# Dealing the selected rows of the last stage over its 128 expert tiles: another count per tile

## The chip, the cores and the metric

One core of one Trainium2 chip runs the whole program. The metric is the device time of one execution in microseconds (us); smaller is better. TensorE (PE) multiplies matrices into PSUM, PEld is its weight load, VectorE (DVE) and ScalarE (ACT) work elementwise, GpSimd (POOL) issues the gathers by index, SyncE (SP) issues the other loads.

## What is computed

A decoder layer of 512 tokens and 1024 channels: a time-mixing half and an attention half, an output projection, and then the expert layer, the only stage that the change touches. Each token has 8 heads with 16 experts each, out of 16384; an expert is one row of `u_tab` and one of `v_tab`, 1024 floats (4 KB) each.

```
def eval_block(args):
    xc, ec, gc = args
    u = u_tab[ec]
    act = jax.nn.gelu(jnp.einsum('cd,chkd->chk', xc, u), approximate=False)
    return jnp.einsum('chk,chkd->cd', act * gc, v_tab[ec])
```

Behind it stand a residual addition and a last RMS norm.

## The kernel before

**Two ways for the experts.** The first three tiles of 128 tokens (384 tokens, `TD`) go through all experts densely: the 16384 experts are 128 expert tiles of 128. For each, the first layer is `hidden` = gelu(x u), 24 matmuls of 384 columns (three passes of split operands over 8 slices of the channels); it is multiplied by a matrix of gates that is zero where a token did not choose the expert, and the second layer (`outputs`, 18 matmuls of 512 columns) adds into six PSUM banks. The fourth token tile (`GT`) fetches only what it chose: 128 selected rows per token, each fetched for the 128 tokens at once by an indirect DMA of 512 KB. Row i takes two steps: `dot(i)` multiplies the fetched u rows with the tokens (DVE), and `combine(k)` adds the fetched v rows, weighted, to `h` (DVE), with k = i − `LAG`, LAG = 24. There are so 128 + 24 = 152 steps; the first 24 have only a dot, the last 24 only a combine.

**The stage's main loop** runs over n = 0..127 expert tiles. The first `NLATE` = 64 of them compute their first layer here; the other 64 had it computed in earlier stages and stored (`hidden_ahead`), and load it. In the order of each engine, tile n holds:

- PE: `hidden` of tile n (only n < 64), then `outputs(n - 1)`. `outputs(n)` waits for `v_lo` (L2302) and `a_lo` (L2305) of n; `hidden` of tile n + 1 waits for its `u_lo` (L2238).
- DVE: `u_lo` for tile n + 1 (n < 64), the dots of this tile's steps (L2256), the gate product (L2298), `v_lo`, `a_lo`, and last the combines of its steps (L2269).
- ACT: the gelu of tile n (L2203), the high halves `u_hi` (L2129), `v_hi` (L2210) and `a_hi` (L2212).
- SP: loads of the dense u and v tiles (512 KB each), of gates (768 KB for four tiles) and of stored first layers (192 KB).
- POOL: one list, u row i (L2110), then v row i − 24 (L2119), and so on, in order. Each table has three buffers (`GB` = 3): u row i waits until dot i − 3 is done, v row k until combine k − 3 is. So POOL's u row i + 1 stands behind v row i − 24.

**What sets the order.** `steps_before(n)` says how many steps are done before tile n; tile n takes the steps from there to `steps_before(n + 1)`. Before: one, two, two steps in turn (five to three tiles) for n < 64, which makes 106, and then three to four tiles; the last step falls in tile 125. ACT takes the gelu of the dots in batches of 16 and asks the same function when a batch is due. At the end ACT waits for all combines, norms `GT`, and the other token tiles follow the last matmuls.

Of the kernel before, what the change touches and what calls it, by code (L numbers as in the profile page):

```python
# [59 lines left out]
NSEL = PH * TOPK  # L60
# [3 lines left out]
NLATE = NKEY - NAHEAD  # L64
# [1875 lines left out]
def experts(nc, S, dram):  # L1940
# [8 lines left out]
    LAG = TOPK + 8  # L1949
# [5 lines left out]
    with ExitStack() as ctx:  # L1955
# [60 lines left out]

        def steps_before(n):

            if n <= NLATE:
                return n * 5 // 3  # L2020
            return min(NLATE * 5 // 3 + (n - NLATE) * 3 // 4, NSEL + LAG)

        def low_done(m):

# [99 lines left out]
        def _(act):  # L2124
# [71 lines left out]
            for n in range(NKEY):  # L2196
                if n < NLATE:
                    act.wait_ge(s_h, NMID + n + 1)
                    if n == 0:
                        written(act, 0)  # L2200
                    if n >= 2:
                        act.wait_ge(s_alo, n - 1)
                    act.activation(act_g[:, n % 2, :], S.ps[:, (NMID + n) % 2, 0:TD], ACT.Gelu).then_inc(s_gelu, 1)  # L2203
                    split_u(NMID + n + 2)
                act.wait_ge(s_v[n % VR], 16 * (n // VR + 1))
                if n == 0:
                    written(act, 1)
                if n >= 2:
                    act.wait_ge(s_o, n - 1)
                act.activation(v_hi[:, n % 2, :], v_raw[:, n % VR, :], ACT.Copy).then_inc(s_vhi, 1)  # L2210
                act.wait_ge(s_gated, n + 1)
                act.activation(a_hi[:, n % 2, :], act_g[:, n % 2, :], ACT.Copy).then_inc(s_ahi, 1)  # L2212
                while dots < NSEL // BATCH and steps_before(n + 1) >= BATCH * (dots + 1) + 2:
                    selected(dots)
                    dots += 1
# [15 lines left out]
        def _(dve):  # L2231
# [48 lines left out]
            for n in range(NKEY):  # L2280
                p = n % 2
                if n < NLATE:
                    split_u(NMID + n + 1)
                some = range(steps_before(n), steps_before(n + 1))
                for i in some:
                    if i < NSEL:
                        dot(i)
                if n < NLATE:
                    dve.wait_ge(s_gelu, NMID + n + 1)
                    hidden = act_g[:, p, :]  # L2290
                else:
                    m = n - NLATE
                    dve.wait_ge(s_alo, n - 1)
                    dve.wait_ge(s_back[m % HR], 16 * (m // HR + 1))
                    hidden = ahead[:, m % HR, :]
                g = n // GN
                dve.wait_ge(s_g[g % GR], 16 * (g // GR + 1))
                v.tensor_tensor(act_g[:, p, :].rearrange("p (s t) -> p s t", t=SW),  # L2298
                                hidden.rearrange("p (s t) -> p s t", t=SW), gates[:, g % GR, :, n % GN, :],
                                ALU.mult).then_inc(s_gated, 1)  # L2300
                dve.wait_ge(s_vhi, n + 1)
                v.tensor_tensor(v_lo[:, p, :], v_raw[:, n % VR, :], v_hi[:, p, :].bitcast(F32),  # L2302
                                ALU.subtract).then_inc(s_vlo, 1)
                dve.wait_ge(s_ahi, n + 1)
                v.tensor_tensor(a_lo[:, p, :], act_g[:, p, :], a_hi[:, p, :].bitcast(F32),  # L2305
                                ALU.subtract).then_inc(s_alo, 1)
                for i in some:
                    if i >= LAG:
                        combine(i - LAG)
# [256 lines left out]
```

## Time and profile before

| | us |
|---|---|
| median of three runs | 1641.79 |
| the runs, lowest to highest | 1639.47 to 1644.02 |
| the profiled execution | 1641.42 |
| its span, first to last instruction | 1639.6 |
| main loop: first dot to last `outputs` | 840.4 to 1630 |
| of it, the 64 tiles with a first layer | to 1361 |

The page gives the busy share of each engine over the whole span. Matmuls are pipelined and the ends of them are modelled, so PE's stalls are read from the starts of its instructions. In a timeline row the first number is the start in us from the span's start, the second the duration, and a bracket at its end gives the engine's idle time ahead of the row and who ended it.

### The profile page before, as it was taken

Reading aid. Unit: us, or ns where it says so; the run is one execution under the profiler, and the core shown is the slowest. Engines: PE = TensorE matmul, PEld = TensorE weight load, DVE = VectorE, ACT = ScalarE, POOL = GpSimd, SP = SyncE. Lnnn points to the kernel's source line nnn. Section 1 sums busy time; section 2 is a strip of 40 time slices with the busy share of each in tenths; the row PEclk is TensorE's granted clock in tenths of the full one; section 3 lists DMA queues with packets and bytes.
Section 4 is the critical chain, followed back from the end, with each engine's and each line's share of the span. In section 5 each row is a group of like instructions: output and inputs, shape, how many; then the busy total and the mean of one; then the engine's idle time right before and its main releaser. Section 6 shows DMA issues by size and latency. Waiting matters only on the chain.

```text
span 1639.6 us, 28159 instructions
## 1 busy us (share of the span) xinstructions
PE 1610.9 (98%) x10827; PEld 1433.4 (87%) x10827; DVE 1287.8 (79%) x2663; ACT 702.2 (43%) x1175; POOL 599.9 (37%) x408
## 2 busy tenths in 40 slices
PE   9999999999999999999999999999999999999997
PEld 7877589888889999999999999999999898888886
DVE  5647676884999987888546678888888899997777
ACT  5234542343333347888733333333333333333334
POOL 3100054303657761000012255665566565442110
PEclk9999999999999999999999999999999999999999
DMA  7332010133343453755697889999999999999994
GB/s 264 103 97 59 1 54 4 32 138 102 103 138 127 141 171 117 282 213 196 250 372 253 283 314 374 331 371 364 354 358 350 368 350 375 413 410 351 327 312 158
DMA packets 130725, 384.51 MB, mean 235 GB/s; under 512 B 12704, under 2 KB 53920, under 8 KB 129568
## 3 DMA queue, kind: packets, MB, share of 16 engines
q1 hardware_dynamic: 83216, 210.18, 36.3%
q0 software_dynamic: 37728, 159.40, 26.0%
q10 hardware_dynamic: 9648, 13.14, 2.2%
q8 instruction: 86, 1.41, 0.3%
q14 instruction: 47, 0.39, 0.1%
HBM read 340.73 MB, written 39.85 MB: 232 GB/s over the span
## 4 chain that ended last, share of the span: by engine, by line
PE 44%; DMA 7%; POOL 4%; DVE 3%; issue 2%; ACT 1%; DVEq 0%; ACTq 0%
PE ps L193 13%; PE ps L194 13%; PE ps L195 13%; DMA u_selected<-in_u_rows,expert_index 6%; PE ps L2367 5%; POOL v_selected L2119 2%; POOL u_selected L2110 1%; DMA wq_raw<-in_u_t 1%; DVE h L2269 1%; DVE v_lo L2302 0%; DVE a_lo L2305 0%; DVE hidden L2298 0%; DVE u_lo L2238 0%; DVE dot_products L2256 0%; DVE h L2324 0%
## 5 line engine op out<-in xcount | busy, mean ns | idle before, releaser
L193 PE MATMUL ps<-v_hi,a_hi 128*128 128x512 f32 x768 | 299.1, 389 | 1.5 <-DVE a_lo L2305 1.5
L194 PE MATMUL ps<-v_lo,a_hi 128*128 128x512 f32 x768 | 298.8, 389 | 0.0
L195 PE MATMUL ps<-v_hi,a_lo 128*128 128x512 f32 x768 | 298.7, 389 | 0.0
L2119 POOL DMA_INDIRECT v_selected<-in_v,expert_index x128 | 188.1, 1469 | 273.8 <-DVE h L2269 256.5
L193 PE MATMUL ps<-xn_hi,u_hi 128*128 128x384 f32 (+1 forms) x768 | 261.1, 340 | 4.9 <-DVE u_lo L2238 2.2
L195 PE MATMUL ps<-xn_hi,u_lo 128*128 128x384 f32 (+1 forms) x768 | 258.4, 336 | 0.0
L194 PE MATMUL ps<-xn_lo,u_hi 128*128 128x384 f32 (+1 forms) x768 | 258.4, 336 | 0.0
L2110 POOL DMA_INDIRECT u_selected<-in_u_rows,expert_index x128 | 176.1, 1376 | 153.8 <-DVE hidden_selected L2256 124.2
L2302 DVE TENSOR_TENSOR v_lo<-wout_raw,v_hi 128x1024 fp32r<-128x1024 f32 x128 | 156.3, 1221 | 69.3 <-ACT v_hi L2210 68.6
L2210 ACT ACTIVATE v_hi<-wout_raw 128x1024 fp32r<-128x1024 f32 x128 | 135.3, 1057 | 154.5 <-PE ps L195 154.5
L2256 DVE CUSTOM_DVE_ANT_0 dot_products<-u_selected,xn_tok 128x1024 bf16<-128x1024 f32 x128 | 154.3, 1219 | 38.6 <-DMA u_selected<-in_u_rows,expert_index 38.4
L1717 POOL TENSOR_TENSOR wq_lo<-wq_raw,wq_hi 128x1024 fp32r<-128x1024 f32 x48 | 121.3, 2530 | 136.5 <-ACT wq_hi L1765 136.5
L193 PEld LDWEIGHTS ps<-v_hi,a_hi 128*128 128x128 f32 x768 | 144.1, 188 | 30.2 <-DVE v_lo L2302 2.5
L195 PEld LDWEIGHTS ps<-v_hi,a_lo 128*128 128x128 f32 x768 | 144.2, 188 | 30.1
L194 PEld LDWEIGHTS ps<-v_lo,a_hi 128*128 128x128 f32 x768 | 144.1, 188 | 27.3
L2269 DVE SCALAR_TENSOR_TENSOR h<-v_selected,act_selected,h 128x1024 f32<-128x1024 f32 x128 | 163.8, 1280 | 4.3 <-DMA v_selected<-in_v,expert_index 1.1
L2238 DVE TENSOR_TENSOR u_lo<-wq_raw,u_hi 128x1024 fp32r<-128x1024 f32 x92 | 112.2, 1220 | 54.4 <-ACT u_hi L2129 54.4
L193 PEld LDWEIGHTS ps<-xn_hi,u_hi 128*128 128x128 f32 x768 | 144.7, 188 | 8.9 <-issue 3.7
L2203 ACT ACTIVATE hidden<-ps 128x384 f32<-128x384 f32 x64 | 31.4, 491 | 275.2 <-PE ps L195 275.2
L194 PEld LDWEIGHTS ps<-xn_lo,u_hi 128*128 128x128 f32 x768 | 144.9, 189 | 2.6
L195 PEld LDWEIGHTS ps<-xn_hi,u_lo 128*128 128x128 f32 x768 | 144.7, 188 | 0.3
L193 PE MATMUL ps<-xn_hi,wq_hi 128*128 128x384 f32 (+1 forms) x384 | 137.0, 357 | 0.0
(337 smaller groups left out, 3029.0 us busy)
## 6 DMA issues: line engine op xcount, KB each, us to landing
wq_raw<-in_u_t SPq DMA_DIRECT2D x128, 512.0 KB, 4.7
wout_raw<-in_v SPq DMA_DIRECT2D x128, 512.0 KB, 7.3
gate_matrix<-gate_stage POOLq DMA_DIRECT2D x6, 4096.0 KB, 13.4
gates<-gate_matrix SPq DMA_DIRECT2D x32, 768.0 KB, 9.3
win_raw<-in_win_t SPq DMA_DIRECT2D x25, 512.0 KB, 3.8
mixed<-hidden_ahead SPq DMA_DIRECT2D x64, 192.0 KB, 7.9
wq_raw<-in_wq_t SPq DMA_DIRECT2D x16, 512.0 KB, 3.6
hidden_ahead<-hidden_route ACTq DMA_DIRECT2D x34, 192.0 KB, 2.2
```

What stands on the lines that cost most here:

```text
L193: nc.tensor.matmul(out, w_hi, m_hi, start=first, stop=False)
L194: nc.tensor.matmul(out, w_hi, m_lo, start=False, stop=False)
L195: return nc.tensor.matmul(out, w_lo, m_hi, start=False, stop=last)
L1717: st.do(pool.tensor_tensor(w_lo[:, n % SPL, :], raw[:, n % RQ, :], w_hi[:, n % SPL, :].bitcast(F32), ALU.subtract), s_lo)
L2110: pool.indirect_dma_start(u_sel[:, i % GB, :], None, u_rows, bass.IndirectOffsetOnAxis(S.expert[:, i:i + 1], 0)).then_inc(s_usel[i % GB], 16)
L2119: pool.indirect_dma_start(v_sel[:, k % GB, :], None, v_rows, bass.IndirectOffsetOnAxis(S.expert[:, k:k + 1], 0)).then_inc(s_vsel[k % GB], 16)
L2210: act.activation(v_hi[:, n % 2, :], v_raw[:, n % VR, :], ACT.Copy).then_inc(s_vhi, 1)
L2238: v.tensor_tensor(u_lo[:, m % 2, :], u_raw[:, (SB + m) % UR, :], u_hi[:, m % 2, :].bitcast(F32), ALU.subtract).then_inc(s_ulo, 1)
L2256: v.tensor_tensor_reduce(products[:, i % 2, :], u_sel[:, i % GB, :], S.xn_tok[:, :], 1.0, 0.0, ALU.mult, ALU.add, h_sel[:, i:i + 1]).then_ ...
L2269: v.scalar_tensor_tensor(S.h[:, GT, :], v_sel[:, k % GB, :], a_sel[:, k:k + 1], S.h[:, GT, :], ALU.mult, ALU.add).then_inc(s_sum, 1)
L2302: v.tensor_tensor(v_lo[:, p, :], v_raw[:, n % VR, :], v_hi[:, p, :].bitcast(F32), ALU.subtract).then_inc(s_vlo, 1)
L2367: last = nc.tensor.matmul(S.ps[:, 2 + 2 * (r % R) + b, at:at + P], rows[r % R][:, q, :], cols[r % R][:, q, :], start=True, stop=True)
```

## The change

`steps_before` has other numbers. Three steps are dealt to each of the first 8 tiles (24 steps, dots alone, since the first combine is step 24), then five to three tiles up to tile 64 (117 steps in place of 106), then five to nine tiles (in place of three to four). The last step falls in tile 126 instead of 125. Nothing else is changed: no instruction is added or removed, the order of POOL's list and of SP's is the same, and the buffers stay.

```diff
         def steps_before(n):
 
-            if n <= NLATE:
-                return n * 5 // 3
-            return min(NLATE * 5 // 3 + (n - NLATE) * 3 // 4, NSEL + LAG)
+            if n <= LAG // 3:
+                return 3 * n
+            m = min(n, NLATE) - LAG // 3
+            return min(LAG + m * 5 // 3 + (max(n, NLATE) - NLATE) * 5 // 9, NSEL + LAG)
```

Counted from the two functions:

| tiles | dots before | dots after | combines before | combines after |
|---|---|---|---|---|
| 0 to 7 | 13 | 24 | 0 | 0 |
| 8 to 63 | 93 | 93 | 82 | 93 |
| 64 to 127 | 22 | 11 | 46 | 35 |

On DVE, tile 0 before (the first row closes the stage ahead of the loop and holds the `u_lo` of tile 1; the second kind of row at L2256 only reads the sum out):

```order
L2238 TENSOR_TENSOR u_lo<-wq_raw,u_hi 128x1024 x7
L2256 ISA dot_products,hidden_selected<-u_selected,xn_tok 128x1024
L2256 ISA hidden_selected 128x1
L2298 TENSOR_TENSOR hidden<-hidden,gates 128x384
L2302 TENSOR_TENSOR v_lo<-wout_raw,v_hi 128x1024
L2305 TENSOR_TENSOR a_lo<-hidden,a_hi 128x384
```

The same place after (lines are one further down in the file):

```order
L2239 TENSOR_TENSOR u_lo<-wq_raw,u_hi 128x1024 x7
L2257 ISA dot_products,hidden_selected<-u_selected,xn_tok 128x1024
L2257 ISA hidden_selected 128x1
L2257 ISA dot_products,hidden_selected<-u_selected,xn_tok 128x1024
L2257 ISA hidden_selected 128x1
L2257 ISA dot_products,hidden_selected<-u_selected,xn_tok 128x1024
L2257 ISA hidden_selected 128x1
L2299 TENSOR_TENSOR hidden<-hidden,gates 128x384
L2303 TENSOR_TENSOR v_lo<-wout_raw,v_hi 128x1024
L2306 TENSOR_TENSOR a_lo<-hidden,a_hi 128x384
```

Two more dots stand ahead of the gate product of tile 0, so all three u buffers are emptied in one tile; tiles 1 to 7 read the same.

On DVE, the end of the loop before, from the last combine (tile 125) to the last `a_lo` (tile 127):

```order
L2269 SCALAR_TENSOR_TENSOR h<-v_selected,act_selected,h 128x1024
L2298 TENSOR_TENSOR hidden<-mixed,gates 128x384
L2302 TENSOR_TENSOR v_lo<-wout_raw,v_hi 128x1024
L2305 TENSOR_TENSOR a_lo<-hidden,a_hi 128x384
L2298 TENSOR_TENSOR hidden<-mixed,gates 128x384
L2302 TENSOR_TENSOR v_lo<-wout_raw,v_hi 128x1024
L2305 TENSOR_TENSOR a_lo<-hidden,a_hi 128x384
```

The same place after:

```order
L2270 SCALAR_TENSOR_TENSOR h<-v_selected,act_selected,h 128x1024
L2299 TENSOR_TENSOR hidden<-mixed,gates 128x384
L2303 TENSOR_TENSOR v_lo<-wout_raw,v_hi 128x1024
L2306 TENSOR_TENSOR a_lo<-hidden,a_hi 128x384
L2270 SCALAR_TENSOR_TENSOR h<-v_selected,act_selected,h 128x1024
L2299 TENSOR_TENSOR hidden<-mixed,gates 128x384
L2303 TENSOR_TENSOR v_lo<-wout_raw,v_hi 128x1024
L2306 TENSOR_TENSOR a_lo<-hidden,a_hi 128x384
```

One combine now stands between the last two tiles, ahead of the gate product of tile 127.

## Rows read from the trace of the kernel before

**Rows 1.** Busy time by stretch: us, PE, PEld, DVE, ACT, POOL, granted clock, DMA share, GB/s.

```profile
955.00:1049.00 94.00, 94.00 (x477) 85.80 (x476) 79.45 (x101) 33.11 (x48) 52.68 (x36) 1.00 0.95 348
1049.00:1286.00 237.00, 236.06 (x1201) 215.68 (x1199) 204.26 (x257) 82.31 (x117) 143.66 (x94) 1.00 0.96 360
1365.00:1622.00 257.00, 257.00 (x1136) 212.80 (x1135) 216.31 (x283) 95.44 (x128) 77.78 (x63) 1.00 0.95 351
```

**Rows 2.** Waits from 955 to 1361: engine line <- whom: us in total, times, longest.

```profile
PEld ps L193 <- DVE v_lo L2302: 1.8, 2, 1.2
```

**Rows 3.** Timeline of PE: starts of `hidden` of tile 1, `outputs` 0, 1 and 53.

```profile
840.55 0.45 PE L193 MATMUL ps<-xn_hi,u_hi 128*128 128x384 f32 x1 [2.20 <-DVE u_lo L2238]
...
846.39 0.39 PE L193 MATMUL ps<-v_hi,a_hi 128*128 128x512 f32 x1
...
854.66 0.39 PE L193 MATMUL ps<-v_hi,a_hi 128*128 128x512 f32 x1
...
1286.27 0.47 PE L193 MATMUL ps<-v_hi,a_hi 128*128 128x512 f32 x1 [0.90 <-DVE a_lo L2305]
```

**Rows 4.** Timeline of DVE, tiles 0 to 2.

```profile
840.42 1.22 DVE L2256 CUSTOM_DVE_ANT_0 dot_products<-u_selected,xn_tok 128x1024 bf16<-128x1024 f32 x1
...
843.23 0.56 DVE L2298 TENSOR_TENSOR hidden<-hidden,gates 128x384 f32<-128x384 f32 x1 [1.58 <-DMA gates<-gate_matrix]
...
844.84 0.55 DVE L2305 TENSOR_TENSOR a_lo<-hidden,a_hi 128x384 fp32r<-128x384 f32 x1
...
846.44 1.22 DVE L2256 CUSTOM_DVE_ANT_0 dot_products<-u_selected,xn_tok 128x1024 bf16<-128x1024 f32 x1
...
847.59 1.22 DVE L2256 CUSTOM_DVE_ANT_0 dot_products<-u_selected,xn_tok 128x1024 bf16<-128x1024 f32 x1
...
857.98 0.55 DVE L2298 TENSOR_TENSOR hidden<-hidden,gates 128x384 f32<-128x384 f32 x1
...
859.59 0.55 DVE L2305 TENSOR_TENSOR a_lo<-hidden,a_hi 128x384 fp32r<-128x384 f32 x1
```

**Rows 5.** Timeline of POOL: the gather of u row 3.

```profile
841.91 0.95 POOL L2110 DMA_INDIRECT u_selected<-in_u_rows,expert_index  x1 [26.90 <-DVE hidden_selected L2256]
```

**Rows 6.** Gathers issued in 841.5:842.8, 847:862, 865:946, 985:1360: median us to landing.

```profile
u_selected<-in_u_rows,expert_index POOLq DMA_INDIRECT x1, 5.3
...
u_selected<-in_u_rows,expert_index POOLq DMA_INDIRECT x4, 9.1
...
u_selected<-in_u_rows,expert_index POOLq DMA_INDIRECT x16, 5.9
...
u_selected<-in_u_rows,expert_index POOLq DMA_INDIRECT x75, 8.5
```

**Rows 7.** DMA from 853 to 860: packets, mean rate, and the gathers' queue (packets, MB, share).

```profile
DMA packets 788, 2.92 MB, mean 417 GB/s; under 512 B 79, under 2 KB 79, under 8 KB 787
...
q0 software_dynamic: 389, 1.46, 51.0%
```

**Rows 8.** Timeline of DVE: `a_lo` of tiles 25 and 53.

```profile
1049.28 0.55 DVE L2305 TENSOR_TENSOR a_lo<-hidden,a_hi 128x384 fp32r<-128x384 f32 x1
...
1285.57 0.55 DVE L2305 TENSOR_TENSOR a_lo<-hidden,a_hi 128x384 fp32r<-128x384 f32 x1
```

**Rows 9.** Chain of waits: one turn from a combine to a combine, three tiles later.

```profile
1058.98 1.21 DVE h L2269
...
1070.52 10.81 DMA u_selected<-in_u_rows,expert_index
...
1084.66 1.21 DVE h L2269
```

**Rows 10.** Timeline of DVE: tiles 126 and 127.

```profile
1620.80 0.55 DVE L2298 TENSOR_TENSOR hidden<-mixed,gates 128x384 f32<-128x384 f32 x1
1623.26 1.23 DVE L2302 TENSOR_TENSOR v_lo<-wout_raw,v_hi 128x1024 fp32r<-128x1024 f32 x1 [1.91 <-ACT v_hi L2210]
```

**Rows 11.** Busy time by stretch, columns as in the first group: the half-clock stretch.

```profile
841.14:844.55 3.41, 3.41 (x13) 3.41 (x12) 1.82 (x4) 0.85 (x2) 0.95 (x1) 0.50 0.37 81
```

## The prediction

> **What bounds the kernel now.** I read the views in this order: busy time by stretch, waits, the timelines of PE and DVE at the first tiles, the landing times of the gathers, and the chain of waits. The first shows one engine that never rests: in the second half of the loop PE is busy 257.00 of 257.00 us, from 955 to 1049 94.00 of 94.00, and from 1049 to 1286 all but 0.94 us of 237; DVE is at 84 to 86% in all three [rows 1]. A busy PE could still be a slow one, so I look at starts: `outputs` of tiles 0 and 1 start 8.27 us apart with 42 matmuls between them, and from there to tile 53 the mean of 52 tiles is (1286.27 − 854.66)/52 = 8.30, waits included [rows 3]. The loop is bound by PE's matmuls, which the change doesn't touch. What else PE loses from 955 to 1361 is two waits of its weight loads for DVE, 1.8 us together [rows 2], and ahead of the loop 2.20 us for `u_lo` of tile 1 [rows 3], which a load ends and no dot. So the most that a better dealing of DVE's work could give is some 2 us of 1641, 0.1%. The question is what the dealing breaks.
>
> **What the change moves.** No instruction is added; 11 dots go from the second half to tiles 0 to 7, and 11 combines from the second half to tiles 8 to 63. I go stage by stage.
>
> *Tiles 64 to 127.* They lose 11 dots of 1.15 us (pitch of two dots, 846.44 to 847.59 [rows 4]) and 11 combines of 1.21 us [rows 9], 26 us of DVE's 216 [rows 1], and 22 gathers of 512 KB. PE had no idle time there [rows 1], so this is worth 0.
>
> *The tail.* One combine now stands ahead of the gate product of tile 127, which starts at 1620.80; `v_lo` behind it waits 1.91 us for ACT's `v_hi` until 1623.26 anyhow [rows 10]. 1.21 us fit into that, worth 0; if that cover were gone, 1.2.
>
> *Tile 0.* Three dots instead of one: from 840.42, 3 x 1.15 us end at 843.87. The gate product waited for its gates until 843.23 before [rows 4], so it moves by 0.64, and `a_lo` of tile 0 ends at 845.39 + 0.64 = 846.03. PE wants it at 846.39 [rows 3]. Worth 0, with 0.36 us left.
>
> *Tile 1.* Here the term lies. All three u buffers are emptied in tile 0 and refilled at once. The gather of u row 3 is issued at 841.91 [rows 5], 0.3 us behind the first dot's end, as before, and takes 5.3 us [rows 6]: it lands at 847.2, when its dot comes up (846.44 + 0.64 = 847.08), and costs nothing. U rows 4 and 5 are issued at about 843.2 and 844.4 (0.95 us for each issue [rows 5], 0.3 between two). Just then SP's queue has its own burst of loads. Some us later, from 853 to 860, DMA is full at 417 GB/s and the gathers' queue gets 51% of it [rows 7], that is 0.524 MB in some 2.5 us. By that, u row 4 lands at 849.7 and u row 5 at 852.2; the third dot ends at 853.35, and `a_lo` ends 2.16 us behind the start of the gate product (857.98 to 859.59 + 0.55 in tile 2 [rows 4]), at 855.5. PE wants it at 854.66 [rows 3]: it waits 0.85 us. The lower end is none: with the DMA engines to itself a gather moves in 1.25 us, u row 5 lands at 849.7, and all is done by 853.0. The upper end is the latency of the four gathers issued from 847 to 862, 9.1 us [rows 6]: u row 5 lands at 853.5, and PE waits 2.15 us. Such a wait could also cost the clock: the wait of 2.20 us ahead of 840.55 [rows 3] was followed by 3.41 us at a granted clock of 0.50, that is at 1.2 in place of 2.4 GHz [rows 11], which is 1.7 us of work lost. So the ends are 0 and 2.15 + 1.7 = 3.9. I take 0.9: the rows of the full DMA stretch are the nearest in place and in load.
>
> The Trainium skill, page "DMA: Bandwidth & Descriptors", section "Anatomy of one DMA — SWDGE (gpsimd) path", fits such a transfer as 2.0 us plus its bytes over 436 GB/s, an estimate of 3.2 us for 512 KB. By it u row 5 would land by 848 and this term would be 0. The trace disagrees: 5.3 us for a lone gather and 9.1 beside SP's burst [rows 6].
>
> *Tiles 2 to 7.* Each buffer turns in a loop of its own: dot 1.15, issue 0.27, landing. It keeps PE's pitch of 8.27 as long as a gather lands within 6.85 us. From 865 to 946, with five rows to three tiles and no v gathers, 16 of them took 5.9 us [rows 6]. Three to a tile ask for 1.57 MB, with 1.24 MB of dense loads some 340 GB/s of 417 [rows 7], and three gathers at 2.5 us each make 7.5 of 8.27 us even at half rate, so no backlog grows. DVE's own work is 4 x 1.15 + 2.16, under 7 us a tile, so it wins back what tile 1 lost. I take 0; the upper end is the rival below.
>
> The share that I used has its rule in the Trainium skill, page "DMA: Bandwidth & Descriptors", section "SWDGE vs HWDGE vs iDMA": inside a DMA engine the gathers and SP's loads stand in different queues that take turns. The 51% of [rows 7] agrees; by an order of arrival the term of tile 1 would go to its upper end.
>
> *Tiles 8 to 63.* Dots with combines ran from tile 14 and now run from tile 8, some six tiles more. There POOL's one list couples both gathers: u row i + 1 stands behind v row i − 24, that waits for a combine, so a turn goes from a combine over five issues and a gather of 10.81 us back to a combine three tiles later, 1084.66 − 1058.98 = 25.7 us [rows 9] against PE's 24.8. DVE so slips: `a_lo` ends at 1049.83 in tile 25 and at 1286.12 in tile 53, 28 tiles at 8.44 us [rows 8], 0.17 a tile over PE's pitch. Some 3.5 us of slack swallow that first (tile 1 of before: `a_lo` some 3.8 us early), and what is over makes the 1.8 us of waits [rows 2]. Six tiles more of slipping cost 6 x 0.17 = 1.0 us; by the turn of 25.7 it would be 6 x 0.29 = 1.8; from below, the first tiles with both (955 to 1049) lost nothing [rows 1], and with another phase the old waits could vanish, −1.8. I take 1.0, the mean over 28 tiles.
>
> **The sum.** 0.9 + 1.0 = 1.9 us more. The profiled execution took 1641.42 us, so 1643.3; it is 0.37 below the median of the three runs, 1641.79, and for the median I forecast 1643.7. By the page's latency it would be 1.0 more, 1642.8.
>
> **The rivals.**
>
> *The gathers land early.* If tile 1 waits for nothing and the later phase is no worse, the sum is between −1.8 and 1.0 and the time 1640 to 1642.8. For it: lone gathers took 5.3 us [rows 6]. Against it: the burst of SP begins within 1.5 us of these issues. Chance 0.12.
>
> *The loop of three buffers.* Slower: in tiles 1 to 7 PE goes at the pace of the gathers. It decides at 6.85 us from issue to landing. For it: the stage with both gathers, at 348 to 360 GB/s [rows 1], nearly what three u rows a tile make, shows 8.5 us over 75 gathers [rows 6]; a buffer then turns in 1.42 + 8.5 = 9.9 us, 1.65 over PE's pitch, and six tiles cost 9.9, with the two terms above 11.8: 1653.6. Against it: there five gathers of two tables are in flight at once and queue behind each other, here never over three. Chance 0.07.
>
> *A long wait in tile 1 that takes the clock with it.* 3.9 + 1.0 = 4.9: 1646.7. For it: 2.15 by the upper end is close to the 2.20 us that went ahead of a half-clock stretch [rows 3, 11]. Against it: it needs 9.1 us for a gather issued ahead of most of SP's burst. Chance 0.07, half of it over the bound of slower.
>
> *The second half was DVE's.* If DVE at 84% [rows 1] set the pace there, 26 us less work would show, down to 1616. Against it: PE at 257.00 of 257.00. Chance 0.02.
>
> **How the numbers follow.** The forecast has 0.72. About 0.3% (4.9 us) is what a measurement here can tell from no change: 1636.9 to 1646.7. Faster: the last rival, 0.02. Slower: 0.07, half of 0.07, and 0.03 for a forecast whose slip in tiles 8 to 63 is larger: 0.14. Same: 0.84. The range takes in the first rival's low end and, above, the clock rival with 1.3 us for the runs' own spread: 1640.0 to 1648.0.
>
> **What would show it.** Right: `outputs(1)` starts about a microsecond late with an idle time ended by `a_lo`; the second and third dots of tile 1 wait for gathers; tiles 3 to 7 keep 8.27 us; PE has no idle time behind 1365; POOL and DMA are less busy there. Wrong: a second stretch at half clock near 858, tiles 2 to 7 apart by over 8.4 us, more than 4 us of PE waiting between 910 and 1361, or fewer PE stalls than before.

## The result, and the profile after

| | before | after |
|---|---|---|
| median of 8 runs each, us | 1641.93 | 1651.76 |
| the runs, lowest to highest | 1639.47 to 1645.13 | 1645.68 to 1654.16 |
| profiled execution, and its span | 1641.42, 1639.6 | 1652.19, 1650.3 |

The ratio is 1.0052, interval 1.004 to 1.0064: slower, by 9.8 us in the medians (some 8.5 by the ratio), and above the forecast range. Lines of the changed kernel are one higher than before (`a_lo` L2306, the dots L2257).

**Where the time went.** Starts of PE in the changed kernel: `outputs` of tiles 0, 1, 2, 4, 5 and 6, and the last matmul of the loop:

```profile
845.57 0.39 PE L193 MATMUL ps<-v_hi,a_hi 128*128 128x512 f32 x1
...
857.38 0.67 PE L193 MATMUL ps<-v_hi,a_hi 128*128 128x512 f32 x1 [3.38 <-DVE a_lo L2306]
...
867.35 0.39 PE L193 MATMUL ps<-v_hi,a_hi 128*128 128x512 f32 x1
...
883.88 0.39 PE L193 MATMUL ps<-v_hi,a_hi 128*128 128x512 f32 x1
...
896.22 0.77 PE L193 MATMUL ps<-v_hi,a_hi 128*128 128x512 f32 x1 [3.91 <-DVE a_lo L2306]
...
907.23 0.39 PE L193 MATMUL ps<-v_hi,a_hi 128*128 128x512 f32 x1
...
1641.18 0.39 PE L195 MATMUL ps<-v_hi,a_lo 128*128 128x512 f32 x1
```

The kernel before, `outputs(6)` and the last matmul of the loop:

```profile
895.99 0.39 PE L193 MATMUL ps<-v_hi,a_hi 128*128 128x512 f32 x1
...
1630.41 0.39 PE L195 MATMUL ps<-v_hi,a_lo 128*128 128x512 f32 x1
```

At a pitch of 8.27, `outputs(1)` was due at 853.84 and starts 3.54 late; the tile behind it takes 9.97, 1.70 more. `outputs(5)` was due at 892.15 and starts 4.07 late; the tile behind it takes 11.01, 2.74 more. Together 12.05 us. Tiles 2 to 4 keep 8.27. Ahead of tile 0 this execution is 0.82 earlier (845.57 against 846.39 [rows 3]). That isn't the change's doing: the last block of matmuls of the stage ahead of the loop, in which the two kernels are the same, starts at 804.59 in place of 805.50. From `outputs(6)` to the end it takes 733.95 where before took 734.42, 0.47 less. 12.05 − 0.82 − 0.47 = 10.76, the whole difference of the spans (10.7).

Behind each wait stands the clock. Busy time by stretch, changed kernel, columns as in [rows 1]:

```profile
857.48:860.89 3.41, 3.41 (x9) 2.64 (x10) 2.89 (x4) 0.98 (x2) 0.94 (x1) 0.50 1.01 414
895.03:901.85 6.82, 5.63 (x13) 4.47 (x14) 6.82 (x11) 2.90 (x5) 3.18 (x3) 0.50 0.77 263
```

The granted clock is 0.50 (1.2 GHz) for 3.41 and 6.82 us, of which PE is at work for 3.41 and 5.63; half of that is about the 1.70 and 2.74.

**Who came late.** Waits from 840 to 920, changed kernel (in total, times, longest):

```profile
DVE dot_products L2257 <- DMA u_selected<-in_u_rows,expert_index: 19.7, 12, 3.6
PEld ps L193 <- DVE v_lo L2303: 7.9, 2, 4.2
PE ps L193 <- DVE a_lo L2306: 7.3, 2, 3.9
```

Behind tile 0 PE waits for DVE twice (its weight load for `v_lo` and itself for `a_lo` are one and the same wait), and DVE waits for gathers twelve times; before it did so once, 3.7 us. Timeline of DVE in tile 1, changed kernel:

```profile
848.46 1.23 DVE L2257 CUSTOM_DVE_ANT_0 dot_products<-u_selected,xn_tok 128x1024 bf16<-128x1024 f32 x1 [2.17 <-DMA u_selected<-in_u_rows,expert_index]
...
851.40 1.22 DVE L2257 CUSTOM_DVE_ANT_0 dot_products<-u_selected,xn_tok 128x1024 bf16<-128x1024 f32 x1 [1.71 <-DMA u_selected<-in_u_rows,expert_index]
...
853.93 1.23 DVE L2257 CUSTOM_DVE_ANT_0 dot_products<-u_selected,xn_tok 128x1024 bf16<-128x1024 f32 x1 [1.30 <-DMA u_selected<-in_u_rows,expert_index]
...
856.68 0.55 DVE L2306 TENSOR_TENSOR a_lo<-hidden,a_hi 128x384 fp32r<-128x384 f32 x1
```

All three dots wait for their rows, and `a_lo` ends at 857.23. POOL's issues of the three rows of tile 1 and of the first and the last row of tile 5:

```profile
841.06 1.69 POOL L2111 DMA_INDIRECT u_selected<-in_u_rows,expert_index  x1 [26.96 <-DVE hidden_selected L2257]
843.05 1.32 POOL L2111 DMA_INDIRECT u_selected<-in_u_rows,expert_index  x1 [0.30 <-issue]
844.67 1.30 POOL L2111 DMA_INDIRECT u_selected<-in_u_rows,expert_index  x1 [0.30 <-issue]
...
876.76 1.69 POOL L2111 DMA_INDIRECT u_selected<-in_u_rows,expert_index  x1 [3.33 <-DVE hidden_selected L2257]
...
881.27 1.02 POOL L2111 DMA_INDIRECT u_selected<-in_u_rows,expert_index  x1 [1.58 <-DVE hidden_selected L2257]
```

Their median us from issue to landing, tile 1 (841 to 845) and tile 5 (876 to 882):

```profile
u_selected<-in_u_rows,expert_index POOLq DMA_INDIRECT x3, 8.3
...
u_selected<-in_u_rows,expert_index POOLq DMA_INDIRECT x3, 11.5
```

Singly, rows 3 to 5 took 7.4, 8.3 and 9.2 us, rows 15 to 17 took 11.0, 11.5 and 11.5. Beside the former SP's queue issues five loads, 2.8 MB (gates, two of u, two of v), the first and the last of them:

```profile
842.11 0.36 SPq L2060 DMA_DIRECT2D gates<-gate_matrix  x1
...
844.71 0.33 SPq L2054 DMA_DIRECT2D wout_raw<-in_v  x1
```

Ahead of the latter it issues four:

```profile
872.63 0.38 SPq L2060 DMA_DIRECT2D gates<-gate_matrix  x1
873.06 0.65 SPq L2048 DMA_DIRECT2D wq_raw<-in_u_t  x1
873.77 0.42 SPq L2054 DMA_DIRECT2D wout_raw<-in_v  x1
875.37 0.33 SPq L2048 DMA_DIRECT2D wq_raw<-in_u_t  x1
```

The gates load waits for the gate product of tile 3 on DVE, and u and v loads queue behind it; released, 2.3 MB are issued within 3.1 us, just ahead of the three gathers of tile 5.

**What stayed.** Busy time by stretch, changed kernel, against [rows 1]:

```profile
955.00:1049.00 94.00, 94.00 (x480) 86.12 (x479) 83.25 (x106) 32.91 (x48) 60.45 (x40) 1.00 0.95 360
1049.00:1286.00 237.00, 236.32 (x1199) 215.57 (x1198) 204.44 (x258) 83.17 (x118) 147.42 (x95) 1.00 0.96 361
1365.00:1622.00 257.00, 257.00 (x1140) 213.43 (x1139) 193.13 (x254) 92.65 (x127) 54.17 (x48) 1.00 0.92 320
```

In the second half DVE works 193 instead of 216 us and PE is busy 257.00 of 257.00, as before: the relief bought nothing.

### The profile page after: what moved, and what is told of

Its sections match the earlier page's. It is cut to its first block, busy times and chain, and to the rows that moved or that the text cites. A ratio compares the mean times of both kernels' runs of the same rounds, so it can differ in the third digit from the quotient of the medians.

```text
span 1650.3 us, 28159 instructions
## 1 busy us (share of the span) xinstructions
PE 1615.2 (98%) x10827; PEld 1436.3 (87%) x10827; DVE 1288.2 (78%) x2663; ACT 700.8 (42%) x1175; POOL 599.3 (36%) x408
## 3 DMA queue, kind: packets, MB, share of 16 engines
q0 software_dynamic: 37728, 159.40, 25.8%
## 4 chain that ended last, share of the span: by engine, by line
PE 47%; DMA 7%; POOL 3%; DVE 2%; issue 2%; ACT 1%; SPq 0%; DVEq 0%; ACTq 0%
PE ps L193 14%; PE ps L194 14%; PE ps L195 14%; DMA u_selected<-in_u_rows,expert_index 6%; PE ps L2368 5%; POOL v_selected L2120 2%; POOL u_selected L2111 1%; DMA wq_raw<-in_u_t 1%; DVE h L2270 0%; DVE v_lo L2303 0%; DVE h L2325 0%; DVE a_lo L2306 0%; SPq L2054 0%; DVE hidden L2299 0%; DVE u_lo L2239 0%
## 5 line engine op out<-in xcount | busy, mean ns | idle before, releaser
L2257 DVE CUSTOM_DVE_ANT_0 dot_products<-u_selected,xn_tok 128x1024 bf16<-128x1024 f32 x128 | 154.7, 1220 | 58.8 <-DMA u_selected<-in_u_rows,expert_index 58.7
```

Source lines behind the costliest of these rows:

```text
L2257: v.tensor_tensor_reduce(products[:, i % 2, :], u_sel[:, i % GB, :], S.xn_tok[:, :], 1.0, 0.0, ALU.mult, ALU.add, h_sel[:, i:i + 1]).then_ ...
```

## The experiments

The theory after the result: *three rows a tile turn all three buffers within one tile, so a gather has 6.85 us from issue to landing, and beside a bunch of SP's loads it takes 7 to 12*. The rivals: the rest of the new dealing (longer stage with combines, later end); SP's loads alone, with buffers of no account; the clock as the main part.

| run | median us | ratio to before, interval |
|---|---|---|
| early dealing alone | 1648.80 | 1.0045, 1.0028 to 1.0062 |
| denser first half behind it alone | 1683.51 | 1.0255, 1.0235 to 1.0275 |
| three a tile from tile 2 | 1652.91 | 1.0061, 1.0044 to 1.0078 |
| change, gates loads later | 1648.83 | 1.0045, 1.0032 to 1.0058 |
| change, loads held | 1654.37 | 1.0085, 1.0071 to 1.0100 |
| change, gates later and loads held | 1649.60 | 1.0046, 1.0033 to 1.0059 |
| change, four u buffers | 1644.52 | 1.0014, 0.9999 to 1.0028 |
| change, four u buffers, gates later | 1643.16 | 1.0009, 0.9999 to 1.0018 |
| before, four u buffers | 1641.85 | 1.0007, 0.9996 to 1.0018 |
| change, waits filled | 1650.27 | 1.0053, 1.0036 to 1.0069 |
| early dealing alone, first wait filled | 1650.40 | 1.0063, 1.0043 to 1.0083 |
| two a tile first | 1639.94 | 0.9993, 0.9974 to 1.0012 |
| two a tile first, four u buffers | 1641.65 | 1.0002, 0.9988 to 1.0015 |
| two a tile, gathers held, 5/3 | 1642.83 | 1.0001, 0.9989 to 1.0013 |
| two a tile, then 3/2 | 1645.63 | 1.0026, 1.0017 to 1.0036 |
| two a tile, gathers held, 3/2 | 1645.71 | 1.0030, 1.0018 to 1.0041 |
| two a tile, gathers held, 11/7 | 1640.42 | 0.9994, 0.9986 to 1.0003 |
| two a tile, gathers held, 8/5 | 1635.46 | 0.9960, 0.9946 to 0.9975 |

**One part alone.** Early dealing, on the function of before:

```diff
+            first = min(3 * n, LAG)
             if n <= NLATE:
-                return n * 5 // 3
+                return max(first, n * 5 // 3)
```

> Three steps to each of the first 8 tiles, as in the changed kernel, but then no step until five to three tiles has caught up (tile 15), and from there the dealing of before to the end. Theory 'three buffers' (the loss lies in tiles 0 to 7, where three dots a tile empty all three u buffers at once and PE waits for a_lo of tiles 1 and 5): as slow as the changed kernel, 1650 to 1653, with PE waits of 3 to 4 us at outputs(1) and outputs(5). Rival 'longer stage' (the loss comes from dots with combines already from tile 8, or from the second half): within 2 us of before, 1640 to 1644.

It carries most of the loss (1.0045 for 1.0052). Two waits were expected; its profiled execution, the fastest of its ten, has one, at tile 1 (waits from 840 to 1361):

```profile
PE ps L193 <- DVE a_lo L2306: 3.4, 1, 3.4
```

The denser first half alone, with the old start:

```diff
-            if n <= NLATE:
+            if n <= LAG // 3:
                 return n * 5 // 3
+            m = min(n, NLATE) - LAG // 3
+            return min(13 + m * 13 // 7 + (max(n, NLATE) - NLATE) * 5 // 9, NSEL + LAG)
```

> The dealing of before in tiles 0 to 7 (13 steps), then 13 steps to 7 tiles up to 117 at tile 64, then five to nine as in the changed kernel: the light second half without the three-a-tile start. The theory that the loss lies in tiles 0 to 7 alone expects before's time plus what a heavier middle costs, 1643 to 1646, and no gain from the lighter second half. Rival 'the second half was DVE's': faster than before by over 5 us.

A light second half reached with 13 rows to 7 tiles in the first costs 41 us, where 1643 to 1646 had been expected. Waits from 955 to 1361:

```profile
PE ps L193 <- DVE a_lo L2306: 19.0, 12, 3.1
```

Besides, four half-clock stretches of 3.41 us lie in this window and two more behind it. The stage with both gathers has a limit of its own, just above five to three; more on it below.

Three a tile, but from tile 2 on (one row in tile 0, two in tile 1):

> One step in tile 0, two in tile 1 as before, then three to each of tiles 2 to 8, then five to three tiles, then three to five. Theory 'SP's bursts': no wait of over 1 us at outputs(1), and one at the next gates load (tile 4 or 5, or 8) of 2 to 4 us remains in some runs: 1643 to 1648. Theory 'three buffers': only the place of the first wait moves (outputs(3) or so), 1649 to 1653.

The wait at tile 1 is gone, and one of 4.2 us stands at tile 5 (ended at 893.3), with smaller ones behind 960. The first two rows of tile 5 took 10.8 us; they were issued from 873.9 on, behind a bunch of four SP loads from 869.8 to 872.9. The wait follows the bunch of loads, not tile 1.

**SP's loads.** Gates loads behind the u and v loads of the last tile of a group of four:

```diff
-                if n % GN == 0 and n + GN < NKEY and n < NLATE - 2:
+                if n % GN == GN - 1 and n < NLATE - GN or n == NLATE - GN:
                     load_gates(n // GN + 1)
```

> The changed kernel; SP loads the gates of the next four tiles (768 KB) at tiles 3, 7, 11 and so on instead of 0, 4, 8, so the load neither stands in the burst of tile 0 nor waits, with two u and v loads behind it, for the gate product of tile 3. Theory 'SP's bursts' (the gathers of tiles 0 and 4 are late because SP's loads come in a burst beside them): the wait at outputs(1) shrinks from 3.5 to 1 to 2 us, that at outputs(4) or (5) goes: 1643 to 1646. Rival 'three buffers, whatever SP does': both waits stay: 1649 to 1653.

Waits from 846 to 955, then the gathers of tile 1 and of tile 5:

```profile
PE ps L193 <- DVE a_lo L2306: 3.3, 1, 3.3
```

```profile
u_selected<-in_u_rows,expert_index POOLq DMA_INDIRECT x3, 8.2
...
u_selected<-in_u_rows,expert_index POOLq DMA_INDIRECT x3, 6.0
```

Tile 5 is cured (6.0 us for 11.5, no wait), tile 1 is as it was. So the gates bunch makes the second wait and not the first. In time the two kernels can't be told apart (1.0045 and 1.0052, with overlapping intervals): here the half clock behind tile 1 lasted 6.83 us in place of 3.41. Then SP was held ahead of its loads of loop tile 1 until the second of the three dots of tile 1 was done, without and with the later gates:

```diff
+                if n == 1:
+                    sp.wait_ge(s_dot, 5)
                 load_u(NMID + UR + n)
```

> The changed kernel with SP held at tile 1 until dot 4 is done, gates loaded as before: two of the three changes of order apart. Theory 'SP's bursts': the wait at outputs(1) shrinks from 3.5 to 1 to 2 us (the gates of tile 4 stay in the burst), the wait at outputs(4) or (5) stays at 2 to 4 us with its half-clock stretch: 1645 to 1649. Rival 'three buffers': 1649 to 1653.

> The changed kernel with gates loaded at tiles 3, 7, 11 as in the run before, and with SP held at tile 1 until dot 4 is done, so that of the dense loads only one u and one v tile (1 MB in place of 3.4) stand beside the gathers of u rows 3 to 5. Theory 'SP's bursts': a_lo of tile 1 is then in time within 1 us (the gathers land by 850 to 851) and no wait of over 1.5 us stays in tiles 0 to 7, with the three dots a tile and the three buffers as they are: 1641 to 1645. Rival 'three buffers, whatever SP does': a wait of 3 us or more at outputs(1) stays, 1647 to 1651.

Held alone, the rows of tile 1 still take 7.6 to 9.6 us, since gates, one u and one v load (1.8 MB) go out among them; `outputs(1)` starts 4.2 us late. With the gates away too they take 6.2 (issued 842 to 846), but the released loads meet the last two rows of tile 2 (852 to 855). Landing of both groups, and the waits from 846 to 955:

```profile
u_selected<-in_u_rows,expert_index POOLq DMA_INDIRECT x3, 6.2
...
u_selected<-in_u_rows,expert_index POOLq DMA_INDIRECT x2, 10.4
```

```profile
PE ps L193 <- DVE a_lo L2308: 8.2, 3, 4.3
```

`outputs(1)` is only 0.6 us late, and 4.6 us appear at tile 2 and 3.7 at tile 6. Both expectations of the loads theory fell, and so did the rival's, that the wait at tile 1 stays whatever SP does: the loads decide where a row is late, and holding them moves the place.

**Buffers.** A fourth buffer for rows of u (`GU = 4` at every use of `GB` for them), in the change, in the change with later gates, and in the kernel before:

> The changed kernel with four buffers for u rows in place of three; nothing else. Theory 'three buffers': a fourth buffer gives a gather 11 us in place of 8.27 minus its dot and issue, the latencies of 7 to 11 us fit nearly, and the waits at outputs(1) and outputs(5) shrink from 3.5 and 4.1 us to under 1 each: 1640 to 1644. Rival 'DMA is simply full' (the bytes of tiles 0 to 7 do not fit however many buffers): the waits stay, 1648 to 1652.

> The changed kernel with a fourth buffer for rows of u and the gates loads of SP issued behind the u and v loads of the fourth tile of each group instead of ahead of those of the first. Apart they gave 1644.5 and 1648.8 for 1651.8. With four buffers the waits left are 1.28 us at the second tile, 0.76 at the sixth and 1.17 at 1056. Theory 'what is left is a gather that lands late behind a bunch of SP's loads': the sixth tile's wait goes, the second's stays or shrinks, 1643 to 1645 (ratio 1.000 to 1.0015). Rival 'the fourth buffer alone already covers everything that the bunch costs': as with four buffers, 1644.5 (ratio 1.0015). Below 1641 (ratio under 0.9995) would mean that the change, given the buffer, is worth something.

> The kernel before with a fourth buffer for the gathered rows of u, and its own dealing (five to three tiles). With the fourth buffer the changed kernel took 1644.5, 7.2 less than with three. Theory 'three rows a tile turn three buffers inside one tile': at five to three tiles a gather has time already, the waits of PE for a_lo in the first half of before are 0.48 and 1.06 us, and the fourth buffer can return no more than these: 1640 to 1643 (ratio 0.999 to 1.000). Rival 'a fourth buffer is worth some 7 us to either dealing' (the gain would then say nothing about the dealing): 1634 to 1637 (ratio 0.995 to 0.997).

In the change, 7.2 of the 9.8 us come back in the medians, some 6 of 8.5 by the ratios (1.0014 for 1.0052). Waits from 846 to 955 with four buffers:

```profile
PE ps L193 <- DVE a_lo L2307: 1.7, 2, 1.1
```

No half clock follows them. From `outputs(0)` to `outputs(63)` before takes 518.48 us in its trace, the change 11.45 more, with the fourth buffer 1.76 more, with later gates too 0.26 more (the medians of these two, 1644.52 and 1643.16, are not clear of each other by their intervals). In the kernel before, the same buffer returns 0.73 us there and is worth nothing in all (1.0007): the shortage is made by three rows a tile, which settles the theory against the loads alone. What the buffer costs stands ahead of the loop, where a fourth gather is now issued among the u loads: PE waits for `u_lo` 3.6 us (kernel before with four buffers, waits from 840 to 1361) where it was 2.2 [rows 3]:

```profile
PE ps L193 <- DVE u_lo L2239: 3.6, 1, 3.6
```

**The clock.** Thirteen products of 512 columns, whose sums nothing reads, ahead of the output products of tiles 1 and 5 of the change:

```diff
+                if n - 1 in (1, 5):
+                    m = NMID + n
+                    pe.wait_ge(s_gelu, m)
+                    for _ in range(13):
+                        nc.tensor.matmul(S.ps[:, (m + 1) % 2, :], S.xn_hi[:, 0, 0:P], S.xn_hi[:, 0, :],
+                                         start=True, stop=True)
                 if 0 < n < NKEY - 1:
                     outputs(n - 1)
```

> The changed kernel; PE runs 13 extra matmuls of 512 columns (3.0 us) into an idle PSUM bank ahead of outputs(1) and outputs(5), the two places where it waits for a_lo. They take none of the wait away and compute nothing that is used. Theory 'the clock takes a part': without an idle PE the half-clock stretches behind 857 and 895 (3.4 and 6.8 us) do not come, which gives back 1.9 + 2.8 = 4.7 us: 1646 to 1648. Rival 'the waits are all of it, half clock costs nothing that DVE would not have cost anyway': no faster than the changed kernel, 1651 to 1653.

It took 1650.27, where 1646 to 1648 had been expected. In its profiled execution the second wait fell at tile 4, ahead of the fill, with a half-clock stretch, and the fill of tile 5 was in the way. So once more with the early dealing alone and tile 1 alone filled:

> The early dealing alone (three a tile to the first eight tiles, the rest as before), and 13 products of 512 columns whose sum nobody reads are put ahead of the output products of the second tile, so that PE runs through most of its wait for the second tile's a_lo (3.59 us without them). The early dealing alone took 1648.8 against 1641.9 to 1643.0 of before. Theory: the loss is the wait (3.6 us) and the half-clock stretch behind it (3.41 us at 0.50, 1.7 us lost): with the wait filled no half-clock stretch follows, the end of a_lo stays where it is, so 1.5 to 2 us come back: 1646.5 to 1647.5 (ratio 1.0025 to 1.0035). Rival 'the clock behind the wait costs nothing that is not given back by slack': 1648 to 1650 (ratio 1.004 to 1.0055). If the fill itself is in the way (the products take longer than the wait), over 1650.

Timeline of PE there, the fill and the first product behind it, and the busy time of that stretch:

```profile
855.32 3.15 PE L2404 MATMUL ps<-xn_hi 128*128 128x512 f32 x13
858.93 0.47 PE L193 MATMUL ps<-v_hi,a_hi 128*128 128x512 f32 x1 [0.46 <-DVE a_lo L2306]
```

```profile
855.00:862.00 7.00, 6.54 (x30) 5.14 (x29) 6.14 (x9) 2.80 (x4) 2.06 (x3) 1.00 1.03 420
```

The fill takes the half clock away (1.00 where it was 0.50): `outputs(1)` is as late as without it (3.6 us), but the tile behind keeps 8.27 us, where it took 9.96. The total didn't show these 1.7 us: this execution had a wait of 3.5 us at tile 5, with a half clock behind it, that the profiled one without the fill didn't have, and the medians are 1650.4 and 1648.8. How often the second wait comes in executions without a profile is open, and with it the clock's share in the median.

**Other dealings.** Two a tile to tile 11, with three and with four buffers:

```diff
-            if n <= NLATE:
-                return n * 5 // 3
-            return min(NLATE * 5 // 3 + (n - NLATE) * 3 // 4, NSEL + LAG)
+            if n <= LAG // 2:
+                return 2 * n
+            m = min(n, NLATE) - LAG // 2
+            return min(LAG + m * 5 // 3 + (max(n, NLATE) - NLATE) * 2 // 3, NSEL + LAG)
```

> Two steps to each of the first 12 tiles (24 steps), then five to three tiles (110 at tile 64), then two to three tiles. Theory 'three buffers': two dots a tile leave one buffer filled ahead, so no wait of over 1 us at outputs(1) or outputs(5), and no stretch at half clock between 850 and 910; 1641 to 1644. Rival 'longer stage': dots with combines begin at tile 12, two thirds of the way from tile 14 to tile 8 not gone, so a third of the changed kernel's loss of 10 us: about 1645.

> Two rows a tile to the first twelve tiles, then five to three tiles, then two to three tiles in the second half, with a fourth buffer for rows of u. With three buffers it took 1639.9 (ratio 0.9993 [0.9974, 1.0012]), and its trace had waits of 0.66 and 1.08 us for a_lo in the first half. Theory: the fourth buffer removes these two waits and no more: 1638 to 1640 (ratio 0.998 to 0.9995), which would be the fastest of these kernels. Rival: gathers issued earlier land among SP's loads and move waits elsewhere: 1640 to 1643 (ratio 0.9995 to 1.001).

Two a tile leaves one buffer ahead, and no wait of PE over 0.7 us remains up to 955: as fast as before. With the fourth buffer one wait of 0.9 us is left in the loop (ended at 1089.1), and PE waits 4.0 us ahead of it where it was 2.3. Next, the gathers held until the first u tile is there (no row in tile 0), against the wait and the half clock ahead of the loop [rows 3, 11]:

```diff
             written(pool, 0)
+            pool.wait_ge(s_uhi, NMID)
             for i in range(NSEL + LAG):
```

> A version meant to beat both: no step in tile 0, two to each of tiles 1 to 12, then five to three and seven to ten; and POOL holds the first u gather until ACT has made u_hi of tile 1, so that the three gathers do not stand beside the loads of u and gates that PE waits for ahead of tile 1 (2.2 to 2.4 us and a half-clock stretch behind it). If these gathers delay those loads: the wait ahead of 840 goes, and its half-clock stretch, 2.3 + 1.7 us: 1636 to 1640. If the gate matrix's stores alone delay them: the wait stays and the time is that of two a tile, 1639 to 1642.

The wait for `u_lo` and the half clock are gone, but five delays of 0.5 to 1.1 us came later, at tiles 21 to 64, at five to three and then 7/10. Three to two instead, without and with the hold:

> Two steps to each of the first 12 tiles, then three to two tiles up to tile 64 (102 steps), then four to five: the load of the middle lowered, the second half's raised. The run with 13 steps to 7 tiles in the middle was 40 us slower, so the middle stands on an edge at five to three. If the waits of PE left there (1 to 2 us) come from that edge, they go, and so does some of the spread between runs: 1637 to 1640 and no run over 1645. If not, as two a tile: 1639 to 1642.

> The same lowered middle (three to two, 100 steps at tile 64, then five to six) with no step in tile 0 and POOL's first gather held back as in the version meant to beat both. That one won 4 us ahead of tile 1 and lost some of it in the middle (waits at tiles 20, 44, 56 and 62). With the lower middle these waits should go: 1634 to 1638. If the heavier second half then waits for DVE, 1640 or more.

In the first half PE doesn't wait for DVE at all then, but what is left over for the second half (4/5 and 5/6) is too much. Gate products of DVE in tiles 71 to 73 of the run without the hold, and the busy time of a stretch:

```profile
1396.78 0.56 DVE L2299 TENSOR_TENSOR hidden<-mixed,gates 128x384 f32<-128x384 f32 x1 [1.72 <-issue]
1401.20 0.55 DVE L2299 TENSOR_TENSOR hidden<-mixed,gates 128x384 f32<-128x384 f32 x1
1405.61 0.55 DVE L2299 TENSOR_TENSOR hidden<-mixed,gates 128x384 f32<-128x384 f32 x1
```

```profile
1380.00:1500.00 120.00, 116.70 (x505) 93.71 (x504) 111.34 (x154) 44.01 (x57) 57.98 (x43) 1.00 1.04 412
```

A tile with a step takes DVE 4.41 us there without idle time, against PE's 4.08, 0.33 more; three in a row use up the 1.03 us by which `a_lo` is early (in the kernel before it ends at 1616.80 in tile 125, and `outputs(125)` starts at 1617.83), a fourth makes PE wait. Longer waits (1.3 and 1.8 us, at tiles 71 and 91) came behind an idle DVE, with the DMA at 412 GB/s. Here, too, a load was late behind a bunch: the stored first layer of tile 71 was issued at 1383.75, 3.1 us behind a gates load, and landed 12.9 us later, at 1396.65, just ahead of the gate product at 1396.78; that of tile 91 took 13.5 us. So the second half wants at most three steps to four tiles, as before has it, and the first half a rate between 3/2 and 5/3:

```diff
+            if n <= LAG // 2 + 1:
+                return 2 * max(n - 1, 0)
+            m = min(n, NLATE) - LAG // 2 - 1
+            return min(LAG + m * 8 // 5 + (max(n, NLATE) - NLATE) * 3 // 4, NSEL + LAG)
```

with the hold, and 11 // 7 for 8 // 5 beside it.

> From the kernel before: POOL holds its first gather until the u tile of the loop's first expert tile is converted (no row in tile 0), two rows a tile in tiles 1 to 12, then eleven to seven tiles up to tile 64, then three to four tiles as before. Theory: (a) the hold takes away the wait and the half clock ahead of the loop (the loop's first outputs started at 842 to 842.7 in the two earlier runs with it, 846.4 in before); (b) one turn of the gathers is 25.7 us for five rows, and at eleven to seven tiles five rows have 26.3 us, so PE waits in the first half for under 1 us; (c) at three to four tiles three tiles with a step in a row use up 1.0 us of DVE's slack of 1.03, so PE doesn't wait in the second half. Sum: 4 us less than before, 1637 to 1639 (ratio 0.9975 to 0.9985). Rival: what the hold gains is given back somewhere, as it was with five to three (1642.8) and three to two (1645.7): 1640.5 to 1643 (ratio 0.999 to 1.001).

> As the run beside it, with eight rows to five tiles in tiles 13 to 63. Theory: five rows have 25.8 us against a turn of 25.7, the edge: PE waits 0 to 2 us in the first half, the second half as there: 1637 to 1640.5 (ratio 0.9975 to 0.9995). Rival: 1641 to 1644 (ratio 0.9995 to 1.0015), waits of over 2 us in the first half.

Eight to five takes 1635.46, 5.4 us (0.4%) less than the kernel before on that chip: faster than both kernels. Its busy time by stretch:

```profile
955.00:1049.00 94.00, 94.00 (x479) 86.04 (x478) 81.32 (x101) 31.55 (x47) 57.22 (x36) 1.00 0.94 348
1049.00:1286.00 237.00, 237.00 (x1206) 216.97 (x1205) 204.42 (x257) 82.02 (x119) 140.50 (x92) 1.00 0.96 356
```

PE is never idle in either, and ahead of the loop there is no half clock. Eleven to seven came out at 1640.42 and so followed the rival. The profiled executions (1638.01 and 1638.28) don't show the difference, because one execution reaches the loop later than another with the same code. Start of the last block of matmuls of the stage ahead, kernel before, eleven to seven, eight to five:

```profile
805.50 3.73 PE L2367 MATMUL ps<-gated_cols,wout_raw 128*128 128x128 f32 x32
...
803.55 3.73 PE L2369 MATMUL ps<-gated_cols,wout_raw 128*128 128x128 f32 x32
...
807.82 3.73 PE L2369 MATMUL ps<-gated_cols,wout_raw 128*128 128x128 f32 x32
```

Counted from there, in us:

| to the start of | before | eleven to seven | eight to five |
|---|---|---|---|
| `outputs(0)` | 40.89 | 37.11 | 37.11 |
| `outputs(63)`, from there | 518.48 | 516.72 | 516.71 |
| `outputs(127)`, from there | 261.68 | 263.11 | 261.79 |
| the end, from there | 13.05 | 15.71 | 12.97 |

The hold gives 3.8 us to both, the lower rate 1.8. Eight to five keeps the 5.5 us. Eleven to seven gives 1.4 back in waits of the second half, and 2.7 at the end: its count puts the last step in tile 127, and the norm of `GT` waits for that combine. ACT's first part of this norm, eleven to seven and eight to five:

```profile
1620.13 0.63 ACT L2172 ACTIVATE u_selected<-h 128x512 f32<-128x512 f32 x1 [2.54 <-DVE h L2271]
...
1620.42 0.61 ACT L2172 ACTIVATE u_selected<-h 128x512 f32<-128x512 f32 x1
```

That is 4.1 of the 5.0 us between the two medians, from one execution of each.

## Why the prediction was wrong

**The bound and the second half: right.** PE is the bound, 26 us less work of DVE behind 1365 were worth 0, and the tail as well. **Tile 0: right**, `outputs(0)` doesn't wait for `a_lo` (it came 0.82 earlier, by the stage ahead).

**Tile 1: right in kind, mis-sized.** The place, the releaser and the order were as forecast. The step that failed is the landing of the rows. The 5.3 us for row 3 [rows 6] were those of a gather while DMA moved 196 GB/s in all, and on them the 2.5 us for each next row were stacked. The rows took 7.4, 8.3 and 9.2 us, the last in place of 7.8; their spacing (848.43, 851.37, 853.90) is near the 2.5, the start is late. The row for that was in the prediction, 9.1 us [rows 6], put at the upper end, with the argument that the gathers go out ahead of most of SP's burst. Only row 3 does, by a microsecond; rows 4 and 5 are issued among its five loads, and would have been at the times that the prediction gave for them (SP's first load stood at 843.00 before). From 846 to 858 the DMA moves 419 GB/s, 45% of it gathers, so what is issued within these few us shares it. A second term was small by a microsecond: POOL's issues ahead of row 5 were put at 0.95 us each and took 1.69 and 1.32, so row 5 went out 1.1 us later against `outputs(0)`. That is most of why the wait was 3.54 where 2.15 was the upper end. Behind it the clock took 1.70, which the forecast had left out of its 0.9 and the rival with the clock had, and its sign is there, a half-clock stretch from 857.48 ("near 858"). That makes 5.2 for 0.9.

The Trainium skill, page "DMA: Bandwidth & Descriptors", section "Anatomy of one DMA — SWDGE (gpsimd) path", would give such a gather an estimate of 3.2 us. The runs disagree: the gathers read here took 5.1 to 11.5 us.

**Tiles 2 to 7: wrong, at 0.** The limit that decides, 6.85 us, was of the right size: with gates later, tiles 4 to 6, whose rows took 5.1 to 6.0 us in the median, lost nothing. In the change single rows of up to 7.8 us in tiles 2 to 4 were still won back, and rows of 11.0 to 11.5 in tile 5 cost 4.07 us and 2.74 of clock. The step that failed is the mean in place of the bunch. That 340 GB/s of 417 leave no backlog holds over a tile; but SP's loads come four tiles' gates at a time, with the u and v loads dammed up behind them. The 5.9 us of 16 gathers [rows 6] were read under a dealing of five rows to three tiles. The rival of the three buffers had the right limit (chance 0.07), but its 1653.6 for 1651.8 is in good part luck: there is no steady pace of the gathers over six tiles, two places make the loss, and over a third of it is the clock, which the rival didn't count.

**Tiles 8 to 63: small, as said, with the sign not.** 1.0 was forecast, −0.5 measured (from `outputs(6)` to the end). The slip of six more tiles, 0.17 us a tile, didn't show as a wait: before lost 0.5 and 1.05 us at tiles 44 and 53, the change 0.8 at tile 49 alone. Why is open. But the turn of 25.7 us for five rows [rows 9], from which it was worked out, orders the runs: 13/7 gives five rows 22.3 us of PE's time and loses 41 us, 5/3 gives 24.8 and loses 1 to 6 in waits, 8/5 gives 25.8 and 3/2 27.6, and neither waits there.

**The chances.** The two rivals with longer gathers had 0.14 together, since the mean rate spoke for the forecast; what was not asked is how the loads stand in time beside the issues, which the SP queue's own timeline shows.

## What to carry to other kernels

A stage whose loads fit on average can still be late in bunches: compare a buffer's time from issue to need with the longest landing beside the other queue's bursts, not with the mean rate or a lone transfer. Emptying all buffers in one tile gives up the lead that hid the latency; an engine that bounds then pays the wait, and at times the clock behind it. Work moved off an engine that wasn't waited for buys nothing, and the place that it is moved to can pay. To compare two single traces, count from a place ahead of the change: here one execution reaches the loop up to 4 us later than another with the same code.

## What was not expected

- Half clock doesn't follow the length of a wait alone. Behind PE's wait for `u_lo` ahead of the loop, 2.2 us in the kernel before led to 3.41 us at 0.50; 2.3 us with two a tile led to none; 3.6 us led to 6.83 with four buffers in the kernel before, and to 3.41 with four buffers and later gates.
- Gathers issued long ahead of their use cost something too: those of the first rows lie among the u loads ahead of the loop. Holding them back, with no row dealt to tile 0, took away a wait and the half clock there, 3.78 us in each of four traces.
